# Attention jobs taken in pairs of an even and an odd head, with both score products back to back and the gate products between pairs in two pieces

## The chip, the cores and the metric

The kernel runs on one core of one Trainium2 chip. The metric is device time in microseconds (us), the median of three runs.

## The reference: one encoder layer

The input is 512 tokens of width 1024, in float32. The layer computes adaptive normalisation from a conditioning vector, one combined projection, two kinds of attention, a gated merge, an output projection, and then a mixture of 64 experts with top 8 routing. The part around the change is the token mixer:

```
proj = h @ w_in                       # q, k, v of 8 + 12 heads of width 64, and 2048 gate columns
o_a  = neighbourhood_attention(...)   # 8 heads on an 8 x 64 grid, windows 8 x 16, with a bias table
for g, (window, dilation) in enumerate(((128, 1), (512, 4), (2048, 16))):
    o_g, lse_g = dilated_window_attention(...)          # 4 heads for each group
w_den = softmax(stack(lses), axis=0)
o_b   = sum(w_den[..., None] * o_stack, axis=0)
gates = sigmoid(proj[..., dil_end:] + b_gate)
return (g_a * (o_a @ w_pa) + g_b * (o_b @ w_pb)) @ w_o
```

## The kernel before

Every engine has its own program, written out by hand, and semaphores tie them together; there is no scheduler. Up to about 260 us the q, k and v columns are projected. Each product is float32 split in a rounded high part and a low part, three products (w_hi by h_hi, w_hi by h_lo, w_lo by h_hi), so a unit of 128 output columns is 3 x 8 = 24 matmuls of 128x512 (L1576). The 16 gate units are left for the attention stage.

The attention stage is a list of 56 jobs (JOBS). Jobs 0 to 7 ("group", dilations 16 and 4) are one head each, over four diagonal tiles of 128x128. Jobs 8 to 23 ("band", dilation 1) and 24 to 55 ("na", neighbourhood attention) are one head and one tile of 128 queries each, against the 2 or 3 key tiles near it, so 128x256 or 128x384 scores, 24 jobs of either width. Before, the four query tiles of a head follow one another. Heads are 64 wide: an even head's q and k lie in partitions 0 to 63, an odd head's in 64 to 127.

One job goes around four engines:
- TensorE, scores (L1656): q by k, contraction over 64 partitions, into one of two banks (job number modulo 2). Every float32 matmul runs as two passes, each with a weight load.
- VectorE, biased_scores (L1128): adds the bias, negates, scales, and takes the row minimum.
- ScalarE, exponential (L809 for groups, L816 otherwise) into prob, one of two buffers, so exponential i waits for the transposes of job i-2.
- TensorE, transposes (L1668); VectorE, transposed_out (L1140), the copy to SBUF; TensorE, values (L1683), into one bank of two for a head; VectorE, head_out (L1154, or L1150 and L1151), which empties the head's bank.

TensorE's program fills the gaps with gate products. filled(steps) says how many of the 384 gate matmuls are done after so many jobs: 3 for each of the first eight, then 7 or 8.

Beside that, each gate unit m (weight columns of 512 KB) must be loaded by DMA, rounded by ScalarE (hi_part, L747), and its low part made by GpSimd (lo_part, L610) before TensorE's unit m. Both engines take this at the point of gates_by(job), some three jobs ahead of TensorE's need. In GpSimd's program it stands ahead of the bias of that job (L638 for na, L644 otherwise); in ScalarE's program it stands ahead of that job's exponential. GpSimd has three bias buffers. Bands have one bias for a head, the other kinds one for each job. VectorE also takes the seven pieces of combine, from position 38 on.

By filled and gates_by, lo_part of units 2 to 15 stands ahead of jobs 9, 12, 15, 18, 21, 24, 27, 30, 34, 37, 40, 43, 46 and 49. Both kernels have these numbers.

Once all 56 jobs are through, the heads are transposed, w_pb and half of w_pa are loaded, and the merge, the output projection and the experts follow, none of which the change touches.

Of the kernel before, what the change touches and what calls it, by code (L numbers as in the profile page):

```python
# [25 lines left out]
NT = S // P  # L26
# [4 lines left out]
NAH, WR, WC = 8, 8, 16  # L31
NG, GH = 3, 4
# [30 lines left out]
def jobs():  # L63


    out = [("group", g, h, None) for g in (2, 1) for h in range(GH)]
    out += [("band", 0, h, t) for h in range(GH) for t in range(NT)]
    out += [("na", 0, h, t) for h in range(NAH) for t in range(NT)]
    return out


JOBS = jobs()
HEAD_OF = []
BIAS_OF = []
_h = _b = -1
for _kind, _g, _hh, _t in JOBS:
    if _t in (None, 0):
        _h += 1
    if _kind != "band" or _t == 0:
        _b += 1  # L80
    HEAD_OF.append(_h)
    BIAS_OF.append(_b)
N_HEADS, N_BIAS = _h + 1, _b + 1


def filled(steps):
# [35 lines left out]
def build(nc, x, c, w_ada, b_ada, g_mix, w_in, b_gate, rpb, w_pa, w_pb, w_o, g_ffn, w_router, e_bias,  # L122
# [6 lines left out]
    with ExitStack() as ctx:  # L129
# [457 lines left out]
        def _(pool):  # L587
# [36 lines left out]
            for j, (kind, g, h, t) in enumerate(JOBS):  # L624
                while lo_done < min(gates_by(j), UNITS + GATE_UNITS):
                    lo_part(w_lo[lo_done % WSLOTS], w_full[lo_done % WSLOTS], w_hi[lo_done % WSLOTS], act_whi, lo_done + 1, pool_wlo)
                    lo_done += 1
                u = BIAS_OF[j]
                if u == done:
                    continue  # L630
                done = u
                if u >= 3:

                    pool.wait_ge(dve_ttr, last_of(BIAS_OF, u - 3) + 1)
                if kind == "na":
                    w = 16 * len(NEAR[t])
                    off = RPAD + 16 * NEAR[t][0] - 16 * t + h * RPBH
                    pool.tensor_tensor(bias[u % 3][:, 0:ROWS * w].rearrange("p (j r c) -> p j r c", r=ROWS, c=16),  # L638
                                       bview(bt8, off, [[16, w // 16], [RPBW, ROWS], [1, 16]]),
                                       bview(nmask[:, t, :], 0, [[16, w // 16], [0, ROWS], [1, 16]]),  # L640
                                       ALU.add).then_inc(pool_bias, 1)
                else:
                    w = 384 if kind == "band" else P
                    pool.tensor_scalar(bias[u % 3][:, 0:w], dist[g][:, 0:w], -SLOPES[g * GH + h] / SCALE, None,  # L644
                                       ALU.mult).then_inc(pool_bias, 1)
# [286 lines left out]
        def _(dve):  # L932
# [209 lines left out]
            def head_out(i):  # L1142
                kind, g, h, t = JOBS[i]
                u = HEAD_OF[i]
                if t is not None and t != NT - 1:
                    return
                dve.wait_ge(pe_pv, i + 1)
                src = ps_o[u % 2][:, 0:NT * HD].rearrange("p (n d) -> p n d", n=NT)
                if kind == "na":
                    link(dve.reciprocal(rz_na[:, h, :], z_na[:, h, :]))  # L1150
                    dve.tensor_tensor(o_na[:, :, HD * h:HD * h + HD], src,  # L1151
                                      bview(rz_na[:, h, :], 0, [[1, NT], [0, HD]]), ALU.mult).then_inc(dve_o, 1)
                else:
                    dve.tensor_copy(og[g][:, :, HD * h:HD * h + HD], src).then_inc(dve_o, 1)  # L1154
# [32 lines left out]
                        link(ins)  # L1187

            dve.wait_ge(act_bt, 7)
            for i in range(NJ + 2):  # L1190
                if i < NJ:
                    biased_scores(i)
                if 1 <= i <= NJ:
                    transposed_out(i - 1)
                if i >= 2:
                    head_out(i - 2)
                if COMBINE <= i < COMBINE + 14 and (i - COMBINE) % 2 == 0:
                    combine((i - COMBINE) // 2)

            for k in range(2):  # L1200
# [315 lines left out]
        def _(pe):  # L1516
# [128 lines left out]
            def scores(i):  # L1645
                kind, g, h, t = JOBS[i]
                q, k, p0, _ = heads(kind, g, h)
                q, k = q[p0:p0 + HD, :], k[p0:p0 + HD, :]
                if i >= 2:

                    pe.wait_ge(dve_ttr, i - 1)
                dst = ps_s[i % 2]
                for q_tile in (range(NT) if t is None else [t]):
                    k0, w = (q_tile, 1) if t is None else (NEAR[t][0], len(NEAR[t]))
                    c0 = P * q_tile if t is None else 0
                    mm = pe.matmul(dst[:, c0:c0 + P * w], q[:, P * q_tile:P * q_tile + P],  # L1656
                                   k[:, P * k0:P * (k0 + w)], start=True, stop=True)
                mm.then_inc(pe_s, 1)
# [29 lines left out]
            pe.wait_ge(act_vout, V_UNITS // 2)  # L1688
            pe.wait_ge(dve_vout, V_UNITS // 2)
            pe.wait_ge(dve_mod, 3)  # L1690
            for i in range(NJ + 2):
                if i < NJ:
                    scores(i)
                    gate_products(filled(i + 1))
                if 1 <= i <= NJ:
                    transposes(i - 1)
                if i >= 2:
                    values(i - 2)
            gate_products(3 * KD * GATE_UNITS)


# [282 lines left out]
```

## Time and profile before

| | us |
|---|---|
| median of three runs | 1476.72 |
| lowest and highest | 1466.37, 1482.48 |
| the profiled execution, first to last instruction | 1483.2 |
| of it the attention stage, first score to last value matmul | about 202 |
| of it the experts, 635 to 1400 us | 765 |

The runs differ among themselves by about 1%. The profile is of one execution, and its span is 0.4% above the median; durations below are of that execution.

### The profile page before, as it was taken

The numbers are of one execution on the slowest core, as the hardware profiler recorded it, in microseconds if no ns is written. First come the engines' busy times: TensorE is split into PE (matmuls) and PEld (weight loads), VectorE is DVE, ScalarE is ACT, GpSimd is POOL, SyncE is SP. The second block draws the span as 40 slices with busy tenths as digits, with TensorE's granted clock in tenths as the row PEclk, the third lists the DMA queues.
The fourth block names the chain that finished last, engine by engine and source line by source line (L and its number), as shares of the span: only waits on it lengthen the run. The fifth ranks groups of instructions, "written<-read, shape, count | busy, mean of one in ns | idle before, by whom it ended". The sixth has DMA issues, their size and how long they took to land.

```text
span 1483.2 us, 15177 instructions
## 1 busy us (share of the span) xinstructions
PE 1359.6 (92%) x4910; PEld 792.9 (53%) x4911; DVE 597.2 (40%) x1426; ACT 331.2 (22%) x729; POOL 304.3 (21%) x261
## 2 busy tenths in 40 slices
PE   0499999999999999899999999999999999999752
PEld 0477787877775445445555455555555555454321
DVE  3745511433353325635333333333333333333257
ACT  2222223333331022111122211222112221112101
POOL 0333633133452000111111111111111111111100
PEclk9699999699999999999999999999999999999977
DMA  9757623013115234358888787877889888887094
GB/s 200 262 194 245 200 85 95 18 45 101 54 33 224 107 130 165 130 195 322 322 316 316 293 307 306 313 303 289 307 325 341 323 314 336 325 325 270 23 355 154
DMA packets 117403, 332.60 MB, mean 224 GB/s; under 512 B 18259, under 2 KB 66930, under 8 KB 88562
## 3 DMA queue, kind: packets, MB, share of 16 engines
q1 hardware_dynamic: 98064, 296.65, 53.4%
q0 software_dynamic: 19008, 33.60, 7.3%
q10 hardware_dynamic: 290, 1.82, 0.9%
q8 instruction: 24, 0.39, 0.1%
q14 instruction: 17, 0.14, 0.0%
HBM read 327.77 MB, written 39.89 MB: 248 GB/s over the span
## 4 chain that ended last, share of the span: by engine, by line
PE 86%; DVE 6%; DMA 5%; ACT 1%; issue 1%; SPq 0%; POOL 0%; POOLq 0%; DVEq 0%
PE bank L1862 31%; PE bank L1576 17%; PE bank L1882 16%; PE bank L1850 4%; PE bank L1761 4%; PE bank L1656 3%; DMA arena<-in_w_ada 3%; PE bank L1683 2%; DVE arena L1498 2%; PE bank L1724 2%; PE bank L1668 1%; PE bank L1788 1%; PE bank L1870 1%; DMA arena<-pair_dram 1%; PE bank L1727 1%; PE bank L1772 1%
## 5 line engine op out<-in xcount | busy, mean ns | idle before, releaser
L1862 PE MATMUL bank<-arena 128*128 128x512 f32 x1056 | 463.7, 592 | 1.4 <-DVE arena L1349 1.4
L1862 PEld LDWEIGHTS bank<-arena 128*128 128x128 f32 x1056 | 200.6, 190 | 254.3 <-issue 254.3
L1882 PE MATMUL bank<-arena 128*128 128x512 f32 x528 | 244.4, 606 | 1.8 <-DVE arena L1399 1.8
L676 POOL DMA_INDIRECT arena<-xn_dram,idx_t x66 | 67.2, 1018 | 651.3 <-DVE idx_t L1381 494.7
L874 ACT ACTIVATE arena<-bank,modc,a 128x128 f32<-128x128 f32 x264 | 99.5, 458 | 451.6 <-PE bank L1850 451.6
L610 POOL TENSOR_TENSOR w_lo<-arena,w_hi 128x1024 fp32r<-128x1024 f32 x46 | 119.2, 2593 | 253.2 <-ACT w_hi L747 253.2
L1576 PE MATMUL bank<-h_hi,w_hi 128*128 128x512 f32 x368 | 150.7, 409 | 2.3 <-DVE h_lo L1054 1.2
L1882 PEld LDWEIGHTS bank<-arena 128*128 128x128 f32 x528 | 95.5, 191 | 98.0 <-issue 96.7
L1576 PE MATMUL bank<-h_hi,w_lo 128*128 128x512 f32 x368 | 147.6, 401 | 0.0
L1576 PE MATMUL bank<-h_lo,w_hi 128*128 128x512 f32 x368 | 147.5, 401 | 0.0
L1399 DVE COPY arena<-bank 128x256 f32<-128x256 f32 x66 | 28.0, 424 | 292.3 <-PE bank L1870 292.3
L1386 DVE TENSOR_SCALAR arena<-bank,a,modc 128x128 f32<-128x128 f32 x264 | 90.0, 403 | 30.2 <-PE bank L1850 30.2
L684 POOL DMA_INDIRECT pair_dram<-arena,idx_r x66 | 67.7, 1026 | 164.1 <-DVE arena L1407 159.5
L1576 PEld LDWEIGHTS bank<-h_hi,w_hi 128*128 128x128 f32 x368 | 70.3, 191 | 25.5 <-issue 9.6
L1576 PEld LDWEIGHTS bank<-h_hi,w_lo 128*128 128x128 f32 x368 | 70.3, 191 | 21.4 <-issue 7.0
L1576 PEld LDWEIGHTS bank<-h_lo,w_hi 128*128 128x128 f32 x368 | 70.6, 192 | 19.8 <-issue 6.9
L747 ACT CAST w_hi<-arena 128x1024 fp32r<-128x1024 f32 x46 | 48.1, 1045 | 141.1 <-DMA arena<-in_w_in 141.1
L888 ACT ACTIVATE arena<-bank,info 128x512 f32<-128x512 f32 x66 | 45.4, 687 | 152.4 <-PE bank L1882 152.4
L1850 PE MATMUL bank<-ident,arena 128*128 128x128 f32 x528 | 69.9, 275 | 1.8 <-DVE arena L1343 1.8
L1406 DVE TENSOR_SCALAR idx_r<-info 128x1 uint32 (+1 forms) x66 | 10.2, 154 | 142.1 <-PE bank L1882 142.1
L1850 PEld LDWEIGHTS bank<-ident,arena 128*128 128x128 f32 x528 | 64.8, 194 | 2.4 <-DVE arena L1343 1.9
L1063 DVE COPY arena<-bank 128x512 f32<-128x512 f32 x15 | 12.8, 852 | 117.0 <-PE bank L1576 117.0
(261 smaller groups left out, 1342.9 us busy)
## 6 DMA issues: line engine op xcount, KB each, us to landing
arena<-in_we_gate SPq DMA_DIRECT2D x66, 1024.0 KB, 8.5
arena<-in_we_up SPq DMA_DIRECT2D x66, 1024.0 KB, 11.0
arena<-in_we_down SPq DMA_DIRECT2D x66, 1024.0 KB, 5.7
arena<-in_w_ada SPq DMA_DIRECT2D x24, 1024.0 KB, 7.1
arena<-in_w_in SPq DMA_DIRECT2D x46, 512.0 KB, 4.2
arena<-pair_dram SPq DMA_DIRECT2D x8, 2048.0 KB, 19.6
arena<-in_x SPq DMA_DIRECT2D x2, 2048.0 KB, 23.2
arena<-in_w_o SPq DMA_DIRECT2D x1, 4096.0 KB, 17.2
```

Source lines behind the costliest of these rows:

```text
L610: pool.tensor_tensor(lo, full, hi.bitcast(F32), ALU.subtract).then_inc(done, 1)
L676: pool.indirect_dma_start(xg[k], None, xn_dram, bass.IndirectOffsetOnAxis(ap=idx_t[:, k, :], axis=0), bounds_check=last_token, oob_is_err= ...
L684: pool.indirect_dma_start(pair_dram, bass.IndirectOffsetOnAxis(ap=idx_r[:, k, :], axis=0), ysb[k], None, bounds_check=last_pair, oob_is_er ...
L747: act.copy(w_hi[u % WSLOTS], w_full[u % WSLOTS]).then_inc(act_whi, 1)
L874: ins = act.activation(hTs[b][:, k, :], bank[0][:, P * k:P * k + P], ACT.Identity, bias=modc[:, 3, k:k + 1], scale=a2[:, k:k + 1])
L888: act.activation(ysb[k][:, 0:512], bank[4][:, :], ACT.Copy, scale=w).then_inc(act_y, 1)
L1386: ins = dve.tensor_scalar(hTs[b][:, k, :], bank[1][:, P * (k - 4):P * (k - 3)], a2[:, k:k + 1], modc[:, 3, k:k + 1], ALU.mult, ALU.add)
L1576: mm = pe.matmul(ps_proj[u % 2][:, :], w[u % WSLOTS][:, P * k:P * k + P], h[:, k, :], start=(i == 0), stop=(i == 3 * KD - 1))
L1761: mm = pe.matmul(bank[4 + u % 4][:, :], merged[:, k, P * n:P * n + P], wo[:, k, 512 * i:512 * i + 512], start=(k == 0), stop=(k == KD - 1))
L1850: mm = pe.transpose(bank[k // 4][:, P * (k % 4):P * (k % 4) + P], src, ident[:])
L1862: mm = pe.matmul(bank[2 + b][:, :], hTs[b][:, j, :], wgu[k][:, :, j, :], start=(j == 0), stop=(j == KD - 1))
L1882: mm = pe.matmul(bank[4 + i][:, :], aT[k % 2][:, j, :], wd[k][:, j, 512 * i:512 * i + 512], start=(j == 0), stop=(j == 1))
```

## The change

The job list interleaves an even and an odd head: (h, t), (h+1, t), then the next t. The tables of heads and of biases are built from the list. TensorE's loop goes in steps of two jobs: both score products, the gate products up to filled(i+1), both jobs' transposes of the pair before, the gate products up to filled(i+2), both jobs' values. VectorE's loop goes in steps of two as well: biased_scores twice, transposed_out twice for the pair before, head_out twice for the pair before that. The loops of ScalarE, GpSimd and SyncE still go job by job, and no buffer is added.

```
-    out += [("band", 0, h, t) for h in range(GH) for t in range(NT)]
-    out += [("na", 0, h, t) for h in range(NAH) for t in range(NT)]
+    out += [("band", 0, h + o, t) for h in range(0, GH, 2) for t in range(NT) for o in range(2)]
+    out += [("na", 0, h + o, t) for h in range(0, NAH, 2) for t in range(NT) for o in range(2)]
...
+HEADS = list(dict.fromkeys(job[:3] for job in JOBS))
+BIASES = list(dict.fromkeys(job[:3] if job[0] == "band" else job for job in JOBS))
+HEAD_OF = [HEADS.index(job[:3]) for job in JOBS]
+BIAS_OF = [BIASES.index(job[:3] if job[0] == "band" else job) for job in JOBS]
...
-            for i in range(NJ + 2):
+            for i in range(0, NJ + 4, 2):
                 if i < NJ:
                     biased_scores(i)
-                if 1 <= i <= NJ:
+                    biased_scores(i + 1)
+                if 2 <= i <= NJ:
+                    transposed_out(i - 2)
                     transposed_out(i - 1)
-                if i >= 2:
-                    head_out(i - 2)
-                if COMBINE <= i < COMBINE + 14 and (i - COMBINE) % 2 == 0:
+                if i >= 4:
+                    head_out(i - 4)
+                    head_out(i - 3)
+                if COMBINE <= i < COMBINE + 14:
                     combine((i - COMBINE) // 2)
...
-            for i in range(NJ + 2):
+            for i in range(0, NJ + 2, 2):
                 if i < NJ:
                     scores(i)
+                    scores(i + 1)
                     gate_products(filled(i + 1))
-                if 1 <= i <= NJ:
+                if i >= 2:
+                    transposes(i - 2)
                     transposes(i - 1)
+                if i < NJ:
+                    gate_products(filled(i + 2))
                 if i >= 2:
                     values(i - 2)
+                    values(i - 1)
```

TensorE, na jobs, before. L1656 is scores, L1576 a gate product, L1668 a transpose, L1683 values.

```order
L1576 MATMUL bank<-h_hi,w_hi_56 128x512 [waits act_gate,pool_wlo]
L1668 MATMUL bank<-ident,arena 128x128 [waits dve_pt,act_exp]
L1668 MATMUL bank<-ident,arena 128x128
L1683 MATMUL bank<-arena 128x64 [waits dve_pt]
L1683 MATMUL bank<-arena 128x64
L1656 MATMUL bank<-arena 128x384 [waits dve_ttr]
L1576 MATMUL bank<-h_lo,w_hi_56 128x512
```

TensorE, na jobs, the changed kernel: from a pair's scores (L1653) to the transposes (L1665) of the pair before.

```order
L1653 MATMUL bank<-arena 128x384 [waits dve_ttr] x2
L1573 MATMUL bank<-h_hi,w_lo_51 128x512
L1573 MATMUL bank<-h_hi,w_hi_54 128x512
L1573 MATMUL bank<-h_lo,w_hi_54 128x512
L1573 MATMUL bank<-h_hi,w_lo_51 128x512
L1573 MATMUL bank<-h_hi,w_hi_54 128x512
L1573 MATMUL bank<-h_lo,w_hi_54 128x512
L1573 MATMUL bank<-h_hi,w_lo_51 128x512
L1665 MATMUL bank<-ident,arena 128x128 [waits dve_pt,act_exp]
L1665 MATMUL bank<-ident,arena 128x128
L1665 MATMUL bank<-ident,arena 128x128 [waits dve_pt,act_exp]
L1665 MATMUL bank<-ident,arena 128x128
```

A score matmul now stands next to another one, and between a job's transposes and its values there is one piece of 7 or 8 gate products, where before there were the rest of two steps.

VectorE, the first na jobs (24 to 26), before. L1128 is biased_scores (the second row of each reads the accumulator), L1140 the copy of transposes.

```order
L1128 ISA arena,nm_na<-bank,arena 128x256 [waits act_exp,pool_bias,pe_s]
L1128 ISA nm_na 128x1
L1140 COPY arena<-bank 128x256 [waits pe_pv,pe_t]
L1128 ISA arena,nm_na<-bank,arena 128x384 [waits act_exp,pool_bias,pe_s]
L1128 ISA nm_na 128x1
L1140 COPY arena<-bank 128x256 [waits pe_pv,pe_t]
L1154 COPY arena<-bank 128x4x64 [waits pe_pv]
```

VectorE, na jobs 26 and 27 of the changed kernel, with the copies of jobs 24 and 25 and the head copies behind them.

```order
L1122 ISA arena,nm_na<-bank,arena 128x384 [waits act_exp,pool_bias,pe_s]
L1122 ISA nm_na 128x1
L1122 ISA arena,nm_na<-bank,arena 128x384 [waits act_exp,pool_bias,pe_s]
L1122 ISA nm_na 128x1
L1134 COPY arena<-bank 128x256 [waits pe_pv,pe_t] x2
L1148 COPY arena<-bank 128x4x64 [waits pe_pv] x2
```

The copy of job i-2 stood ahead of biased_scores of job i; it now stands behind biased_scores of jobs i and i+1.

GpSimd, the changed kernel, from job 24 on: L632 is the bias of an na job, L604 is lo_part.

```order
L632 TENSOR_TENSOR arena<-arena,nmask 128x256 [waits dve_ttr] x2
L632 TENSOR_TENSOR arena<-arena,nmask 128x384 [waits dve_ttr]
L604 TENSOR_TENSOR w_lo_53<-arena,w_hi_56 128x1024 [waits act_whi]
L632 TENSOR_TENSOR arena<-arena,nmask 128x384 [waits dve_ttr] x3
```

The place of lo_part is what it was, between the biases of jobs 26 and 27; jobs 26 and 27 are now one pair.

## Rows read from the trace of the kernel before

**Rows 1.** The page: the span, and busy time by engine.
```profile
span 1483.2 us, 15177 instructions
PE 1359.6 (92%) x4910; PEld 792.9 (53%) x4911; DVE 597.2 (40%) x1426; ACT 331.2 (22%) x729; POOL 304.3 (21%) x261
```

**Rows 2.** Stretches: us, PE, PEld, DVE, ACT, POOL busy, PEclk, DMA share, GB/s.
```profile
259.80:294.70 34.90, 34.90 (x165) 29.71 (x165) 14.43 (x76) 12.70 (x62) 6.15 (x7) 0.66 0.01 3
294.70:461.40 166.70, 166.63 (x830) 124.35 (x830) 65.29 (x185) 53.62 (x131) 70.36 (x69) 1.00 0.19 55
```

**Rows 3.** Waits in 257 to 461 us: who for whom, total us, times, longest.
```profile
POOL w_lo L610 <- ACT w_hi L747: 94.7, 14, 9.8
...
DVE arena L1128 <- POOL arena L638: 20.1, 9, 3.0
```

**Rows 4.** Chain that ended last, 405 to 425 us: start, us, what.
```profile
410.44 0.84 PE bank L1656 x2
411.27 2.05 PE bank L1576 x8
413.32 0.22 PE bank L1668 x2
413.54 0.39 PE bank L1683 x4
...
417.55 0.63 PE bank L1656 x2
418.17 1.82 PE bank L1576 x7
```

**Rows 5.** Chain that ended last, groups, 282 to 296 us.
```profile
281.46 1.58 PE bank L1576 x3
...
289.28 0.89 PE bank L1576 x3
...
290.61 0.84 PE bank L1683 x8
```

**Rows 6.** Timeline 359.5 to 365.3 us: jobs 26 and 27 on ScalarE, GpSimd, VectorE.
```profile
359.62 0.62 ACT L816 ACTIVATE arena<-arena,nm_na 128x384 f32<-128x384 f32 x1 [2.56 <-DVE nm_na L1128]
...
360.24 1.03 ACT L747 CAST w_hi<-arena 128x1024 fp32r<-128x1024 f32 x1
...
361.35 2.37 POOL L610 TENSOR_TENSOR w_lo<-arena,w_hi 128x1024 fp32r<-128x1024 f32 x1 [6.01 <-ACT w_hi L747]
...
364.50 0.42 DVE L1128 CUSTOM_DVE_ANT_0 arena<-bank,arena 128x256 f32<-128x256 f32 x1 [2.53 <-POOL arena L638]
```

**Rows 7.** VectorE by form, 294.7 to 461.4 us: xcount, busy us, mean ns, idle before.
```profile
L1128 DVE CUSTOM_DVE_ANT_0 arena<-bank,arena 128x384 f32<-128x384 f32 x24 | 13.4, 557 | 22.0 <-POOL arena L638 11.9 <-PE bank L1656 9.9
L1140 DVE COPY arena<-bank 128x384 f32<-128x384 f32 x24 | 13.4, 556 | 29.0 <-PE bank L1668 28.9
L1140 DVE COPY arena<-bank 128x256 f32<-128x256 f32 x24 | 10.2, 424 | 28.8 <-PE bank L1668 28.8
```

**Rows 8.** Timeline 295 to 313 us: job 8's exponential, unit 2, group copies, a band's bias.
```profile
295.84 0.51 ACT L816 ACTIVATE arena<-arena 128x256 f32<-128x256 f32 x1 [0.65 <-DVE arena L1128]
...
297.87 0.69 DVE L1140 COPY arena<-bank 128x512 f32<-128x512 f32 x1 [2.07 <-PE bank L1668]
298.03 2.37 POOL L610 TENSOR_TENSOR w_lo<-arena,w_hi 128x1024 fp32r<-128x1024 f32 x1 [9.79 <-ACT w_hi L747]
...
298.71 0.42 DVE L1154 COPY arena<-bank 128x256 f32<-128x256 f32 x1
...
311.06 1.18 POOL L644 TENSOR_SCALAR arena<-dist 128x384 f32<-128x384 f32 x1
```

**Rows 9.** TensorE after 175 us, and two clock stretches: the sixth figure is PEclk.
```profile
177.32 0.20 PE L1608 MATMUL bank<-ident,bg_rows 16*128 16x16 f32 x1 [2.16 <-issue]
...
178.40:181.80 3.40, 3.40 (x12) 2.22 (x10) 0.00 (x0) 1.04 (x1) 2.35 (x2) 0.50 0.07 18
260.30:284.10 23.80, 23.80 (x88) 19.78 (x86) 7.76 (x46) 8.22 (x40) 4.97 (x6) 0.50 0.00 1
```

More of the change, by code:

```diff
@@ L66, in jobs @@
     out = [("group", g, h, None) for g in (2, 1) for h in range(GH)]
-    out += [("band", 0, h, t) for h in range(GH) for t in range(NT)]
-    out += [("na", 0, h, t) for h in range(NAH) for t in range(NT)]
+    out += [("band", 0, h + o, t) for h in range(0, GH, 2) for t in range(NT) for o in range(2)]
+    out += [("na", 0, h + o, t) for h in range(0, NAH, 2) for t in range(NT) for o in range(2)]
     return out
 JOBS = jobs()
[L73 to L83, printed above, removed]
+HEADS = list(dict.fromkeys(job[:3] for job in JOBS))
+BIASES = list(dict.fromkeys(job[:3] if job[0] == "band" else job for job in JOBS))
+HEAD_OF = [HEADS.index(job[:3]) for job in JOBS]
+BIAS_OF = [BIASES.index(job[:3] if job[0] == "band" else job) for job in JOBS]
+N_HEADS, N_BIAS = len(HEADS), len(BIASES)
 def filled(steps):
@@ L628, in _ @@
                 u = BIAS_OF[j]
-                if u == done:
+                if u <= done:
                     continue
```

## The prediction

> **What bounds the kernel now.** I read the page first, then the stretches, the waits of the attention stage, its chain, and last the timeline around one late bias. The page gives TensorE 92% of the span and no other engine more than 40% [rows 1]. In the attention stage it is fuller still: 34.9 of 34.9 us while the eight group jobs run, 166.6 of 166.7 us in bands and na [rows 2]. So this stage is as long as TensorE's own work, and whatever is saved there is saved in the time, as long as nobody else becomes late. The clock is a second thing to see: the groups ran at 0.66 on average, 23.8 us of them at 0.50, which is 1.2 GHz; from there on it is 1.00 [rows 2, 9].
>
> The waits show what is hidden at present. GpSimd waits 94.7 us for ScalarE's cast, 14 times, and VectorE waits 20.1 us for GpSimd's bias [rows 3]. TensorE hardly notices: its transposes come a whole step later. This is cover, and the change alters cover, so I price both.
>
> **What a pair saves on TensorE.** On the chain a 384 wide score takes 0.84 us and a 256 wide one 0.63 [rows 4]. The difference, 0.21, is what 128 columns cost in two passes; 384 columns then stream for 0.63 and 0.21 is overhead. The product behind it pays as well: eight products take 2.05 and seven 1.82, so one is 0.23, eight are 1.84, and the first of them costs 0.21 extra. One visit to the 64-partition products costs 0.42 beyond streaming. There are 56 visits, and 28 afterwards: 28 x 0.42 = **11.8 us saved**.
>
> The two jobs of a pair use different halves of the rows and different banks, so they may also overlap. In program order they stand as A1, A2, B1, B2 (two passes each). If starts stay in order, only A2 and B1 can run side by side: at most 0.315 in each of the 12 wide pairs, 0.21 in each of the 12 narrow ones, 0.107 in 4 group pairs, 6.7 in all. No overlap at all is the other bound, 0. B1 must also load its weights, 0.11, the spacing of value matmuls (0.84 less 0.39 for four of them) [rows 4, 5]. If that waits for A2's start, what is left is 12 x 0.205 + 12 x 0.10 = **3.7 us saved**, which I take; it lies in the middle.
>
> The values lose a little. Four value matmuls take 0.39 where 4 x 0.11 would be 0.45: the first one's weight load hides behind the transpose ahead [rows 4]. The second job of a pair follows values, so it pays 0.06 to 0.11: 28 x 0.08 = **2.2 us added**. Cutting the gate products in two I cost at nothing: products go over into transposes without an extra piece now (0.22 for two transposes [rows 4]); the other way round, transposes ahead of products, is not in these rows, and I bound it at 0 to 0.1 for each pair, 0 to 3 us in all, and take 0. No DMA is issued at another place: SyncE's loads wait for units and heads, whose order along the stage is what it was.
>
> **What the pairs make late.** VectorE takes its work in the order written. It now does biased_scores(i) and biased_scores(i+1) before it copies the transposes of i-2, and TensorE has only one gate piece (7 or 8 x 0.23) between those transposes and values(i-2). If the bias of job i+1 is late, the copies behind it are late, and TensorE stands.
>
> Five biases are late by construction: lo_part stands in front of the bias of the odd job of a pair for jobs 9, 27, 37, 43 and 49 (15 and 21 are bands without a bias of their own). lo_part needs ScalarE's cast, the cast stands behind the exponential of the even job, and this exponential waits for the transposes of i-2, since prob has two buffers. So the chain cannot start before the pair's transposes. Its length is in the trace: exponential of 26 at 359.62, cast at 360.24, lo_part at 361.35, bias, biased_scores of 27 at 364.50, so 4.88 us [rows 6]. Counted from the end of transposes(i-2), and with 0.6 or 0.45 for biased_scores with its accumulator read and 0.56 or 0.42 for a copy [rows 7]:
> - Pair 26, 27: 4.88 + 0.6 + 0.42 = 5.9. Job 24 opens a head, so it also waits for the copy of 25 and a head copy, 0.42 each: 6.7. Due at 0.22 (transposes of 25) + 8 x 0.23 = 2.06. Wait 4.7.
> - Pair 36, 37: 4.88 + 0.6 + 0.56 = 6.0, due at 0.33 + 7 x 0.23 = 1.9. Wait 4.1.
> - Pair 42, 43: 4.88 + 0.6 + 0.42 + 0.42 + 0.6 (head with its reciprocal, estimated from the 0.42 copy) = 6.9, due at 2.06. Wait 4.9.
> - Pair 48, 49: 4.88 + 0.45 + 0.42 = 5.75, due at 1.8. Wait 3.9.
> - Pair 8, 9: from the exponential at 295.84 to the end of lo_part at 300.40 are 4.56; band bias 1.18, scores 0.45, two group copies 0.69, a head copy 0.42 make 8.0 [rows 8]. Due at 0.44 + 8 x 0.23 = 2.3. Wait 5.7.
>
> Together **23.3 us added**. For the even positions (24, 30, 34, 40, 46) the chain starts with the odd exponential of the pair before, a step of 6 to 7 us earlier, and is nearly covered: I count 1.5 for pair 34, 35, which opens a head. Where pairs of groups run at full clock, four biased_scores for each job, two copies and two head copies come to about 5.3 us after a pair's first score against 4.4 on TensorE: 0.9 each for two pairs. The last two pairs have no scores behind them as cover, 0.5 each. That is **4 us added**; the bounds are 0 and 8.
>
> **The clock.** After 2.16 us without work ahead of 177.32 the clock stood at 0.50 for 3.4 us, and in the groups it stayed there for 23.8 us [rows 9]. The five waits are twice as long. At 0.50 three products take 1.58 instead of 0.89 [rows 5], so 44% of such a stretch is lost: 5 x 3.4 x 0.44 = **7.5 us added**. Bounds: 0, if work piles up just right, and 15, if each stretch is twice as long. The slow stretch of the groups may end earlier or later than now; 23.8 x 0.44 = 10 us are at stake there, which I enter as 0, with 6 to either side.
>
> **Sum.** -11.8 - 3.7 + 2.2 + 23.3 + 4 + 7.5 = +21.5 us on a span of 1483.2. The span is 0.4% over the median of 1476.7, which changes nothing in a difference of this size: 1476.7 + 21.5 = 1498, 1.5% slower.
>
> The page TensorEngine Tiling (Array Packing) of the Trainium skill, under Key Properties, says that a change of the tiling mode drains TensorE while a change of tile within a mode does not. The 0.42 of a visit agrees with the first half; by the second the pair keeps the saving of 11.8, and without it the sum would be +33 before any loss of overlap.
>
> **Rivals.**
> - *Both jobs run fully side by side.* Then a pair streams like one job: 12 x 0.63 + 12 x 0.42 + 4 x 0.85 = 16 us saved instead of 3.7, and the result is +9, 1486, no difference that can be told. For it: separate halves and banks. Against it: A2 needs the rows that A1 is streaming through, and B1 stands behind A2 in the program. By the page TensorE: Matmul & The Clock Gate of the Trainium skill (Part 3, Packing small matmuls) matmuls in different row groups start some 4 ns apart but always in program order; the packed span would give this rival, the order speaks for mine. Chance 0.10.
> - *The late bias stays hidden (the other side).* If the chain from the exponential to the copy fitted behind TensorE's work, as its like does now (20.1 us of waits on VectorE cost TensorE nothing [rows 3]), the waits and the clock would drop out: -11.8 - 3.7 + 2.2 + 1 = -12, 1464; with full overlap -24, 1452. The point that decides is the time from transposes(i-2) to values(i-2): 2 us are there, 5.8 to 8 needed. Chance 0.08.
> - *No lasting fall of the clock, and the groups recover sooner:* +21.5 - 7.5 - 6 = +8, 1485. Chance 0.12.
> - *The pair isn't cheaper.* If moving from one half to the other costs what leaving them costs, 11.8 and 3.7 are gone: +37, 1514. No score in the trace follows one in the other half, so no row excludes it. Chance 0.12.
> - *The clock stays low for 20 us after a wait or two,* as in the groups: 10 us more, 1508 to 1518. Chance 0.10.
> - My forecast: 0.48.
>
> **How the numbers follow.** A measurement of this kernel tells about 1% from nothing, 15 us, judging by its three runs. Faster by over 1% needs the hidden bias together with good overlap: 0.06. Within 1%: the first and third rival, most of the second, and the low edge of my own: 0.26. Slower by over 1%: 0.68. The range must take in the first rival and both ends of the clock, less the run's own 0.5%, and reach to the cases at 1514 and 1518: 1476 to 1522.
>
> **What would show it.** In the profile after: TensorE's waits for VectorE's copy or head copy (L1134, L1148) of 4 to 6 us at five places, each behind a wait of VectorE for GpSimd's bias; the clock at 0.50 right after some of them; a score pair of 384 columns at 1.0 to 1.3 us on the chain instead of 1.68; the first product after scores paying its extra 28 times. I am wrong if TensorE stays at 100% from 294 us on, or if the attention stage is shorter than 202 us.

## The result, and the profile after

The changed kernel takes 1492.78 us (median of 4 runs, 1489.92 to 1497.48) against 1473.24 for the kernel before (4 runs, 1466.37 to 1482.48): 1.0118 times as long, 95% interval 1.0081 to 1.0154. It is slower by 19.5 us; forecast were 21.5 more, at 1498. The total is close, but by luck: the overlap of two jobs' scores was put some 10 us too small, the profiled execution of the kernel before lay some 12 us above its usual runs, and the two offset each other.

The page of the changed kernel: span, busy time by engine, TensorE's busy tenths and its clock. They answer to [rows 1]. (In the changed kernel L1653 is scores, L1573 a gate product, L1665 a transpose, L1680 values, L1122 biased scores, L1134 the copy of transposes, L1145 and L1148 head copies, L604 the low part, L741 the cast, L632 and L638 the biases.)
```profile
span 1489.6 us, 15177 instructions
PE 1341.4 (90%) x4910; PEld 784.6 (53%) x4911; DVE 588.1 (39%) x1426; ACT 328.8 (22%) x729; POOL 301.1 (20%) x261
PE   0499999898888999899999999999999999999853
PEclk9999999899989999999999999999999999999977
```
TensorE does less, 1341.4 us where it was 1359.6, and the span is longer. The holes lie in the attention stage, which TensorE had filled before [rows 2].

Stretches of the changed kernel, with the columns of [rows 2]: the group jobs, the rest of the stage, and three stretches at half clock.
```profile
257.60:281.85 24.25, 22.91 (x162) 19.63 (x162) 12.39 (x74) 12.75 (x64) 6.12 (x7) 0.93 0.05 15
281.85:472.40 190.55, 164.76 (x841) 129.01 (x840) 58.98 (x187) 52.17 (x127) 68.99 (x69) 0.89 0.17 52
274.20:277.60 3.40, 3.40 (x17) 2.78 (x17) 1.86 (x16) 0.00 (x0) 0.00 (x0) 0.50 0.00 0
356.10:362.90 6.80, 5.53 (x17) 3.98 (x18) 2.50 (x10) 1.28 (x3) 1.24 (x2) 0.50 0.13 30
420.90:431.10 10.20, 7.89 (x25) 5.85 (x26) 4.43 (x13) 1.28 (x3) 2.06 (x3) 0.50 0.00 0
```
The stage takes 214.8 us (24.25 and 190.55), where it took 202.7 (259.8 to 462.5). In the second stretch TensorE is idle for 25.8 of 190.55 us. The clock has changed places: 3.4 us at 0.50 in the groups, where [rows 9] had 23.8, and 40.8 us in five stretches behind them, where there was none. Two of the five are shown.

Who made TensorE wait: its timeline, each row a value matmul, the wait and its releaser in brackets.
```profile
292.97 0.45 PE L1680 MATMUL bank<-arena 128*128 128x64 f32 x1 [5.74 <-DVE arena L1148]
...
357.37 0.87 PE L1680 MATMUL bank<-arena 128*128 128x64 f32 x3 [4.84 <-DVE arena L1148]
...
385.61 0.41 PE L1680 MATMUL bank<-arena 128*128 128x64 f32 x2 [1.18 <-DVE arena L1145]
...
396.27 0.32 PE L1680 MATMUL bank<-arena 128*128 128x64 f32 x1 [4.33 <-DVE arena L1134]
...
423.21 0.45 PE L1680 MATMUL bank<-arena 128*128 128x64 f32 x1 [5.28 <-DVE arena L1145]
...
449.44 0.47 PE L1680 MATMUL bank<-arena 128*128 128x64 f32 x1 [3.81 <-DVE arena L1134]
```
Five waits of 24.0 us in sum, at the five late biases; the row at 385.61 is a smaller one, at pair 34, 35. What made the second of them, pair 26 and 27, is to be read as in [rows 6]:
```profile
350.57 0.62 ACT L810 ACTIVATE arena<-arena,nm_na 128x384 f32<-128x384 f32 x1 [4.09 <-PE bank L1665]
...
351.18 1.03 ACT L741 CAST w_hi<-arena 128x1024 fp32r<-128x1024 f32 x1
...
352.29 2.34 POOL L604 TENSOR_TENSOR w_lo<-arena,w_hi 128x1024 fp32r<-128x1024 f32 x1 [7.16 <-ACT w_hi L741]
...
354.59 2.75 POOL L632 TENSOR_TENSOR arena<-arena,nmask 128x384 f32<-128x384 f32 x3
...
355.66 0.56 DVE L1122 CUSTOM_DVE_ANT_0 arena<-bank,arena 128x384 f32<-128x384 f32 x1 [6.83 <-issue]
...
356.14 0.75 DVE L1134 COPY arena<-bank 128x256 f32<-128x256 f32 x2
...
356.81 0.74 DVE L1148 COPY arena<-bank 128x256 f32<-128x256 f32 x2
```
Exponential, cast, low part, bias, biased scores of job 27, and only then the copies and head copies on which TensorE waits. From 350.57 to the first copy at 356.14 are 5.6 us, without a gap of more than 0.13.

Waits in the stage, 257 to 472 us: who for whom, total us, times, longest (for [rows 3]).
```profile
POOL w_lo L604 <- ACT w_hi L741: 121.0, 14, 16.3
...
PEld bank L1680 <- DVE arena L1134: 31.1, 11, 6.1
...
DVE arena L1122 <- POOL arena L632: 17.7, 4, 5.4
...
PE bank L1680 <- DVE arena L1148: 11.9, 4, 5.7
...
PE bank L1680 <- DVE arena L1134: 8.8, 4, 4.3
```
VectorE waits for GpSimd's biases about as long as before (17.7 for L632 and 4.3 for L638, where it was 20.1 and 2.8), five times instead of ten and twice as long each. The waits of TensorE for VectorE's copies (L1680) are new; the kernel before has none of them.

Last the pieces of a pair on the chain, for [rows 4]: start, us, what.
```profile
322.31 0.84 PE bank L1680 x8
323.15 0.84 PE bank L1653 x4
323.99 2.05 PE bank L1573 x8
326.04 0.44 PE bank L1665 x4
326.48 1.63 PE bank L1573 x7
```
The four passes of two jobs' scores take 0.84, which is what the two passes of *one* took before. Narrow pairs take 0.63, again one job's time. The first product behind scores still pays its 0.21 (2.05 for eight), the products behind transposes pay nothing extra (1.63 for seven).

### The profile page after: what moved, and what is told of

Its sections match the earlier page's. It is cut to its first block, busy times and chain, and to the rows that moved or that the text cites. A ratio compares the mean times of both kernels' runs of the same rounds, so it can differ in the third digit from the quotient of the medians.

```text
span 1489.6 us, 15177 instructions
## 1 busy us (share of the span) xinstructions
PE 1341.4 (90%) x4910; PEld 784.6 (53%) x4911; DVE 588.1 (39%) x1426; ACT 328.8 (22%) x729; POOL 301.1 (20%) x261
## 4 chain that ended last, share of the span: by engine, by line
PE 84%; DVE 6%; DMA 5%; issue 2%; ACT 1%; POOL 1%; SPq 0%; DVEq 0%; POOLq 0%; ACTq 0%
PE bank L1864 30%; PE bank L1884 16%; PE bank L1573 16%; PE bank L1852 4%; PE bank L1763 4%; DMA arena<-in_w_ada 3%; PE bank L1680 3%; DVE arena L1495 2%; PE bank L1653 2%; PE bank L1726 2%; PE bank L1774 1%; PE bank L1872 1%; PE bank L1790 1%; DMA arena<-pair_dram 1%; PE bank L1729 1%
## 5 line engine op out<-in xcount | busy, mean ns | idle before, releaser
L604 POOL TENSOR_TENSOR w_lo<-arena,w_hi 128x1024 fp32r<-128x1024 f32 x46 | 117.2, 2550 | 279.2 <-ACT w_hi L741 279.2
L1573 PE MATMUL bank<-h_hi,w_hi 128*128 128x512 f32 x368 | 151.4, 412 | 2.3 <-DVE h_lo L1048 1.2
L1573 PE MATMUL bank<-h_lo,w_hi 128*128 128x512 f32 x368 | 149.4, 406 | 0.0
L1573 PE MATMUL bank<-h_hi,w_lo 128*128 128x512 f32 x368 | 148.9, 405 | 0.0
L1573 PEld LDWEIGHTS bank<-h_hi,w_hi 128*128 128x128 f32 x368 | 71.5, 194 | 21.6 <-issue 5.2
L1573 PEld LDWEIGHTS bank<-h_lo,w_hi 128*128 128x128 f32 x368 | 71.7, 195 | 19.0 <-issue 5.6
L1573 PEld LDWEIGHTS bank<-h_hi,w_lo 128*128 128x128 f32 x368 | 71.4, 194 | 18.4 <-issue 4.0
L741 ACT CAST w_hi<-arena 128x1024 fp32r<-128x1024 f32 x46 | 48.1, 1045 | 142.3 <-DMA arena<-in_w_in 142.3
L1122 DVE CUSTOM_DVE_ANT_0 arena<-bank,arena 128x128 f32<-128x128 f32 (+2 forms) x80 | 29.8, 409 | 115.6 <-issue 47.0
L1680 PE MATMUL bank<-arena 128*128 128x64 f32 x304 | 42.8, 295 | 27.1 <-DVE arena L1148 11.9
## 6 DMA issues: line engine op xcount, KB each, us to landing
arena<-in_w_o SPq DMA_DIRECT2D x1, 4096.0 KB, 17.1
```

What stands on the lines that cost most here:

```text
L604: pool.tensor_tensor(lo, full, hi.bitcast(F32), ALU.subtract).then_inc(done, 1)
L741: act.copy(w_hi[u % WSLOTS], w_full[u % WSLOTS]).then_inc(act_whi, 1)
L1573: mm = pe.matmul(ps_proj[u % 2][:, :], w[u % WSLOTS][:, P * k:P * k + P], h[:, k, :], start=(i == 0), stop=(i == 3 * KD - 1))
L1680: mm = pe.matmul(ps_o[u % 2][:, HD * q:HD * q + HD], pT[i % 2][:, c0:c0 + P], vbuf[:, kt, f:f + HD], start=(j == 0), stop=(j == len(near) ...
```

## The experiments

All are edits of the changed kernel (e5 and e11: of the kernel before). The median is set against that of the kernel before on the same chip. "Stage" is the attention stage in the profiled execution, with TensorE's waits in it and its time at 0.50. The sentences under the experiments compare medians as they stand. The runs were made on several chips, on which the kernel before has medians of 1473.2 to 1479.0, so differences from the changed kernel are sure to a few us only: by the ratios, e1 is 33 us below it, e4 41 and e7 14, and e8 is 43 above it.

| kernel | median us | before | ratio (95%) | stage | waits | at 0.50 |
|---|---|---|---|---|---|---|
| before | 1473.24 | | | 202.7 | 0 | 23.9 |
| changed | 1492.78 | 1473.24 | 1.0118 (1.0081 to 1.0154) | 214.8 | 27.1 | 44.4 |
| e1 | 1462.87 | 1478.99 | 0.9894 (0.9842 to 0.9947) | 186.0 | 7.0 | 20.5 |
| e2 | 1464.94 | 1478.99 | 0.9898 (0.9845 to 0.9951) | 191.0 | 2.8 | 13.7 |
| e3 | 1487.06 | 1478.99 | 1.0062 (1.0032 to 1.0093) | 209.1 | 20.6 | 30.7 |
| e4 | 1454.10 | 1478.99 | 0.9839 (0.9785 to 0.9892) | 176.1 | 3.6 | 6.8 |
| e5 | 1472.13 | 1473.55 | 0.9994 (0.9973 to 1.0015) | 202.7 | 0 | 23.9 |
| e6 | 1449.80 | 1473.55 | 0.9846 (0.9812 to 0.9881) | 169.2 | 0.8 | 3.4 |
| e7 | 1476.46 | 1473.55 | 1.0022 (0.9997 to 1.0048) | 193.2 | 12.5 | 17.1 |
| e8 | 1532.77 | 1473.55 | 1.0412 (1.0374 to 1.0449) | 254.0 | 47.8 | 78.5 |
| e9 | 1457.99 | 1478.69 | 0.9863 (0.9818 to 0.9908) | 175.9 | 3.6 | 3.4 |
| e10 | 1466.61 | 1478.69 | 0.9909 (0.9878 to 0.9940) | 186.1 | 1.3 | 6.8 |

**e1: ScalarE's casts and GpSimd's low parts moved ahead of the even job.** Both go by gates_by. No low part stands between the biases of a pair any more.
```diff
         def gates_by(step):
-            return UNITS + filled(step + 3) // (3 * KD) + 1
+            return UNITS + filled((step | 1) + 3) // (3 * KD) + 1
```


> The changed kernel with one number altered: ScalarE's cast and GpSimd's low part of a gate unit are taken at the even job of a pair, never between the two. Theory (late bias of the odd job makes TensorE stand five times, and those waits pull the clock down): the five waits of 3.8 to 5.7 us shrink to 0 to 1.5, and the stretches at half clock behind them go, so some 22 us of waits and 15 of clock: about 1455 us. Rival 1 (the half-clock stretches come from the denser mix of small products, not from the waits): only 22 us, about 1471. Rival 2 (VectorE is late whatever the bias does): no change, 1492.

29.9 us less than the changed kernel: the waits, with the half clock behind them, are what made it slow. It came out between the two expectations. Three of the five places keep a shorter wait, 1.98, 0.98 and 1.60 us, where the low part now stands ahead of the even job's bias; e4, which keeps it behind the odd job's, has none there. And 20.5 us at half clock are left.

**e2: e1 with two tiles of the same head in a pair.** Both jobs of a band or na pair then read the same half of the rows.
```diff
-    out += [("band", 0, h + o, t) for h in range(0, GH, 2) for t in range(NT) for o in range(2)]
-    out += [("na", 0, h + o, t) for h in range(0, NAH, 2) for t in range(NT) for o in range(2)]
+    out += [("band", 0, h, t) for h in range(GH) for t in range(NT)]
+    out += [("na", 0, h, t) for h in range(NAH) for t in range(NT)]
```


> As e1_cast_even, but the job list of before: pairs are two query tiles of one head, so both score products of a pair lie in the same row half. It undoes the even and odd head alone. Theory (score products of the two halves stream at the same time, all of it): 12 x 0.63 + 12 x 0.42 = 12.6 us slower than e1. If the pair only saved the visit's overhead, no difference from e1. Group jobs still pair an even and an odd head.

Only 2.1 us more than e1. Its stage is 5.0 longer, though with 4.2 less in waits and 6.8 less at half clock. Without its waits and what half clock costs (the price is worked out below) it is 12.4 longer, as the theory wanted, but the order of jobs moved the waits as well, and why was not looked into; e10 repeats the question where hardly any wait is left.

**e3: e1 with both gate pieces behind the scores,** none between transposes and values.
```diff
                     scores(i + 1)
-                    gate_products(filled(i + 1))
+                    gate_products(filled(i + 2))
```


> As e1_cast_even, but all gate products of a pair stand in one piece ahead of the transposes, so nothing stands between transposes and values. Theory (the second piece hides VectorE's copies): a wait of 0.6 to 1.0 us in each of some 27 pairs, 16 to 27 us slower than e1. Rival (the copies are quick enough, and the longer piece ahead of the transposes gives the late bias more cover): within 5 us of e1.

24.2 us more than e1: the second piece is cover that hides VectorE's copies. 13.6 us of it are more waits, and 10.2 us more stand at half clock; the other 5 to 6 us are not accounted for. The waits of e3, in the stage, and a step of its chain:
```profile
PEld bank L1680 <- DVE arena L1134: 27.2, 28, 2.8
```
```profile
330.79 3.64 PE bank L1573 x15
334.43 0.23 PE bank L1665 x2
...
335.03 0.41 DVE arena L1134
...
335.44 0.34 DVE arena L1148
...
335.92 1.08 PE bank L1680 x8
```
All 28 pairs wait. The copies stand on the chain, with nothing of TensorE's own between its transposes and its values.

**e4: the changed kernel with the low part behind the bias where an odd job has a new bias.** At the even jobs all stays as it was.
```diff
+                late = j % 2 and BIAS_OF[j] > done
+                if not late:
                     while lo_done < min(gates_by(j), UNITS + GATE_UNITS):
                         lo_part(...)
...
                     pool.tensor_scalar(bias[u % 3][:, 0:w], ...)
+                if late:
+                    while lo_done < min(gates_by(j), UNITS + GATE_UNITS):
+                        lo_part(...)
```


> The changed kernel with GpSimd's program alone altered: where a low part stood ahead of the bias of an odd job, it stands behind that bias. ScalarE's cast stays where it is. Theory (it is the bias behind the low part that is late, not the cast by itself): the five waits go as in e1, 1450 to 1460 us. Rival (the cast between the two exponentials costs by itself, through ScalarE): waits of 1 us or more stay at the five places and the time stays above 1475.

38.7 us less than the changed kernel, and faster than the kernel before. From 264 us to the end of the stage TensorE is busy for 165.59 of 169.20 us, all at full clock:
```profile
257.10:433.20 176.10, 172.46 (x1000) 138.88 (x1000) 71.45 (x261) 64.74 (x191) 75.84 (x76) 0.98 0.20 59
264.00:433.20 169.20, 165.59 (x974) 133.24 (x973) 69.60 (x245) 61.55 (x175) 74.78 (x74) 1.00 0.20 60
```
The place of one operation on GpSimd, an engine 20% busy, is the whole difference from the changed kernel. It is moved at the five places and at a sixth, job 5 in the groups (unit 1); there the edit took no wait away, since both kernels have two of 0.67 us in the groups. This also leaves the even jobs' biases in time, which e1 had made late.

**e5: the kernel before, its low parts moved in the same manner.** This asks whether the move is worth something without pairs. It is made at every job from 8 on that has a new bias, even or odd.
```diff
+                late = j >= 8 and BIAS_OF[j] != done
```
The rest of the edit is e4's.

> The kernel before, with GpSimd's low part moved behind the bias of its job from job 8 on, the same kind of edit as e4, and nothing of the change. A control: VectorE's 20 us of waits for late biases should go, but TensorE never stood for them, so the time should not move (within 0.5%). If it gets faster by 1% or more, part of e4's gain has nothing to do with pairs.

No difference (0.9994, 0.9973 to 1.0015). VectorE's wait for the bias went, and TensorE had never waited:
```profile
259.30:461.90 202.60, 202.53 (x1000) 154.93 (x1000) 81.93 (x261) 67.00 (x191) 76.47 (x76) 0.94 0.16 47
```

**e6: e4, head copies first in VectorE's step, and the groups' score products alternating between the heads of a pair, tile by tile.**
```diff
             for i in range(0, NJ + 4, 2):
+                if i >= 4:
+                    head_out(i - 4)
+                    head_out(i - 3)
                 if i < NJ:
                     biased_scores(i)
...
+                for q_tile in range(NT):
+                    for o in range(2):
+                        kind, g, h, t = JOBS[i + o]
...
+                        last[o] = pe.matmul(ps_s[(i + o) % 2][:, c0:c0 + P * w], ...)
```


> e4 with two more edits: the group jobs' score products alternate between the two heads tile by tile, so all of them can stream in twos (now only about half do), and VectorE empties the finished heads before a pair's biased scores instead of behind the copies. Theory: 4 x 0.56 = 2.2 us from the groups and some 2 us of the remaining waits for head copies; 1449 to 1451. Rival: the group stretch merely waits longer for ScalarE or VectorE, 1454.

The lowest median, 1449.80, 23.8 us below the kernel before on its chip. That it beats e4 is not shown: its ratio is 0.9846 and e4's 0.9839, though its stage is 6.9 us shorter. Both jobs' scores now wait for both banks. (From here on L1659 or L1663 is scores, L1579 a gate product, L1671 a transpose, L1686 values.) Its stage, and its chain in the groups:
```profile
259.70:428.90 169.20, 168.32 (x1000) 135.04 (x1000) 72.75 (x261) 64.73 (x191) 75.97 (x76) 0.99 0.21 61
```
```profile
269.49 1.09 PE bank L1663 x16
270.58 0.89 PE bank L1579 x3
```
Sixteen passes of a group pair in 1.09. In the changed kernel, head after head, they take 1.64:
```profile
266.79 1.64 PE bank L1653 x16
268.43 0.91 PE bank L1573 x3
```

**e7: the changed kernel with the copies ahead of the second bias.** GpSimd stays as it was.
```diff
                     biased_scores(i)
-                    biased_scores(i + 1)
...
                     head_out(i - 4)
                     head_out(i - 3)
+                if i < NJ:
+                    biased_scores(i + 1)
```


> The changed kernel with VectorE's order alone altered: first job's biased scores, then the two copies and the head copies, then the second job's biased scores. The biases stay as late as they are. Theory (TensorE stands because the copies are queued behind the late second job): the waits of 4 to 6 us ahead of the values go, but the second job's scores are read so late that the next pair's second score product waits about 2 us at the same five places; in all 8 to 12 us of waits instead of 27, 1465 to 1480. Rival (order on VectorE doesn't matter, the bias must come anyway): 1490 or more.

16.3 us less than the changed kernel. The low parts are as late as ever, but no copy is queued behind them. What is late next is the following pair's score product, which needs the bank that biased_scores(i+1) empties:
```profile
PE bank L1654 <- DVE nm_na L1122: 8.1, 4, 2.3
...
PEld bank L1681 <- DVE arena L1134: 4.5, 5, 1.3
```
Five waits of 1.5 to 2.3, four of them in the first row, where there were five of 3.8 to 5.7.

**e8: the opposite of e1, all ten low parts between the biases of a pair.**
```diff
-            return UNITS + filled(step + 3) // (3 * KD) + 1
+            return UNITS + filled((step - 1 | 1) + 3) // (3 * KD) + 1
```


> The changed kernel with the casts and low parts of the even jobs moved to the odd job of the same pair, so that they too stand between the two jobs: units 7, 9, 10, 12 and 14 get a late odd bias besides those of 2, 8, 11, 13 and 15. It doubles the suspected cost. Theory: five more waits of 4 to 5.5 us, and a stretch at half clock behind each: 25 to 40 us slower than the changed kernel, 1518 to 1533. Rival (the waits belong to the odd positions' other work, not to the low part): under 5 us slower.

40.0 us more than the changed kernel, at the upper end of what the doubled cost should give: ten waits of 3.8 to 5.75 us, 46.1 of the 47.8 in the table, and 78.5 us at half clock.
```profile
256.40:510.40 254.00, 206.17 (x1000) 160.16 (x1000) 71.51 (x261) 65.39 (x191) 74.93 (x76) 0.85 0.14 41
```

**e9: e4 with the group heads in the order 0, 2, 1, 3,** so that both jobs of a group pair use the same half of the rows.
```diff
-    out = [("group", g, h, None) for g in (2, 1) for h in range(GH)]
+    out = [("group", g, h, None) for g in (2, 1) for h in (0, 2, 1, 3)]
```


> e4 with the group jobs' heads in the order 0, 2, 1, 3, so that both heads of a group pair lie in the same row half; bands and na as in e4. It asks why the groups' stretch at half clock is 3 to 7 us in all paired kernels and 24 us before. Theory (score products that stream in twos bring the clock up): the stretch is 20 us or more again, and with the lost overlap, 4 x 0.5, the time is 8 to 12 us above e4. Rival (pairing as such, fewer visits, or the moment at which the stage begins): the stretch stays at 3 to 7 us and only 2 us are lost.

The theory was that overlapping halves hold the groups' clock up, and asked for 20 us or more at half clock here. It fell: in the profiled execution the groups run at full clock from end to end without any overlap. By the ratios e9 takes 3.5 us more than e4; 2 us of lost overlap were expected.
```profile
260.70:286.00 25.30, 23.94 (x167) 20.73 (x168) 13.10 (x77) 12.75 (x64) 7.34 (x8) 1.00 0.09 25
```

**e10: e4 with e2's job list,** to measure the overlap where hardly a wait is left.
```diff
-    out += [("band", 0, h + o, t) for h in range(0, GH, 2) for t in range(NT) for o in range(2)]
+    out += [("band", 0, h, t) for h in range(GH) for t in range(NT)]
```
na likewise.

> e4 with the job list of before for bands and na: a pair is two query tiles of one head, both score products in the same row half. e2 asked this on top of e1, where waits differed; here none are left. Theory (in a pair of an even and an odd head all four passes stream in twos): 12 x 0.63 + 12 x 0.42 = 12.6 us above e4, 1467. If only passes A2 and B1 overlapped, 3.7 to 6.3 us above e4.

12.5 us more than e4 by the medians, 10.3 by the ratios. The same stretch of the chain, 380 to 392 us, first of e4 and then of e10:
```profile
383.08 0.63 PE bank L1659 x4
...
388.65 0.84 PE bank L1659 x4
389.50 2.05 PE bank L1579 x8
```
```profile
382.18 1.27 PE bank L1659 x4
383.45 2.02 PE bank L1579 x8
...
388.93 1.27 PE bank L1659 x4
```
Each pair of e10 is a 384 wide and a 256 wide job, since the four tiles of a head have 2, 3, 3 and 2 key tiles near them:
```profile
L1659 PE MATMUL bank<-arena x4: 376/430/587, 382.1 to 383.1; 64*128 64x384 f32 x2, 64*128 64x256 f32 x2
```
Together in the same half the two take 1.27. Apart, each with its own visit, they took 0.84 and 0.63, 1.47 in sum [rows 4]. So a pair saves 0.20 in the scores by staying among the 64-row products, and 0.21 more because only one product behind scores pays extra. In e4 a pair is two wide jobs at 0.84 or two narrow ones at 0.63, 0.735 on average, so the halves running side by side save another 0.53 for each pair, 12.8 us in 24 pairs where 12.6 were expected. Over the stage, less waits and half clock, e10's work is 181.7 us and e4's 169.4, 12.3 apart.

**e11 and e12: each kernel profiled once more, unchanged.**

> The kernel before once more, for a second profile: its profiled execution has a span of 1483.2, about 12 us above the median time of its runs, and the span difference to the changed kernel is 6.4 us where the medians differ by 19.5. Theory (executions of the kernel before differ in how long TensorE stays at half clock in the groups and at the start): if this execution is faster, its stretches at half clock are shorter, by 2 us for each us of time. Rival: the clock stretches are the same 24 us in the groups, and a difference, if any, lies in the start.

> The changed kernel once more, for a second profile. Theory: the five waits of 3.8 to 5.8 us stand at the same places, to 0.3 us, and each is followed by a stretch at half clock; the groups again have 3 to 7 us at half clock before the first long wait, so that this belongs to the paired program and not to one execution.

The changed kernel repeats itself: five waits of 5.72, 4.84, 4.33, 5.27 and 3.81, a stage of 215.7, 47.8 us at 0.50, time 1497.03. The kernel before doesn't quite: time 1481.23, span 1479.5, 13.7 us at 0.50 in the groups where it had 23.9.
```profile
259.60:457.50 197.90, 197.79 (x1000) 150.90 (x1000) 80.09 (x261) 66.89 (x191) 76.47 (x76) 0.97 0.17 49
```
The other execution of it on that chip had a span of 1468.5. e5, which is as fast as the kernel before, shows the same: its profiled execution has a span of 1482.2 and 23.9 us at half clock in the groups, its nine others 1466.3 to 1476.3. So the three profiled executions of kernels without pairs lie some 8 to 12 us above the median of the others, while that of the changed kernel (1489.6) stands among its own (1488.2 to 1495.0).

## Why the forecast came out

For the terms I need the price of half clock. The two profiles of the kernel before run the same instructions without a wait; 202.7 less 197.9 us for 23.9 less 13.3 us at 0.50 (0.4 of the 13.7 lie ahead of the stage) is 0.45 of such a stretch, the pieces of [rows 5] gave 0.44, and I take 0.46 of the time in which TensorE works at 0.50. The stage without waits and without that loss is 191.7 us in both profiles before, 170.2 and 170.1 after. Pairing saves about 21.5 us of TensorE's work.

| step | forecast | measured | from |
|---|---|---|---|
| visits, 28 fewer | -11.8 | -11.8 | 1.27 for a wide and a narrow job in one half, not 1.47 (e10); the extra 0.21 behind scores once, not twice |
| the two halves side by side | -3.7 | **-13.8** | 12 x 0.63, 12 x 0.42, 4 x 0.31; e10 gives 12.8 for the first two |
| values of the second job | +2.2 | +1.4 | 0.84 for 2 x 0.39, 1.28 for 2 x 0.62 |
| products cut in two | 0 | 0 | 1.63 for seven behind transposes |
| five late biases | +23.3 | +24.0 | the five waits |
| small waits | +4 | +3.1 | .67, .67, 1.18, .32, .30 |
| clock | +7.5 | **+6.4** | about +15.8 behind the waits (34.5 of the 40.8 us at 0.50 are work), -9.4 in the groups |
| sum in the stage | +21.5 | +9.3 | the stage grew by 12.1 |

Of the stage's 12.1 us the terms leave 2.8 without a place. The overlap is summed from pieces of the chain, and the work saved, 21.5, is 2.7 less than the 24.2 that the pieces give; where these went is not known.

**What held.** The chain of the late bias held link by link, at the five places named: 5.7, 4.7, 4.1, 4.9 and 3.9 were forecast, 5.74, 4.84, 4.33, 5.28 and 3.81 measured. e1, e4 and e7 take it away in three manners and win 29.9, 38.7 and 16.3 us; e8 doubles it and loses 40.0. It takes the pairs to make the low part cost anything: in the kernel before, where a job's copy stands behind one biased_scores and not two, moving it changes nothing (e5). The small waits were at the places named and somewhat shorter: 1.18 for 1.5 at pair 34, 35, 0.67 for 0.9 in the groups, 0.3 for 0.5 at the end.

**What failed.** The step that was mis-sized is the overlap. I took the program order A1, A2, B1, B2 as the order of starts, bounded the gain at 6.7 us, and entered 3.7; it is about 13.8, beyond the bound. A pair of 384 wide jobs, for which I named 1.0 to 1.3 us as the sign, takes 0.84. That was the first rival's mechanism, given 0.10. The one row with all four score passes of such a pair: duration least, median and most, then first and last start.
```profile
L1653 PE MATMUL bank<-arena x4: 482/534/587, 328.9 to 329.3; 64*128 64x384 f32 x4
```
Four passes of about 0.5 within 0.9 us. Their starts are 328.873 and 328.879, then 329.299 and 329.306. Each job signals once, with its last pass, and the last two carry the signals, so the first two are A1 and B1. B1 starts 6 ns after A1, and 420 ns *ahead* of A2, which stands before it in the program. My second reason, B1's weight load, fell with it: the load goes early too.

The clock was wrong in both its parts, in opposite directions. Behind the five waits it stays at 0.50 for 6.8 to 10.2 us, not 3.4. I had bounded the cost at 15 us, with each stretch twice as long; it is about 15.8. In the groups, entered as 0 with 6 to either side, 20.5 us of half clock are gone, worth 9.4. e9 rules out the overlap as the reason; pairs as such, or the shorter stretches between products that come with them, remain. What decides it was not found: in pairs the groups have 0 us at half clock in e7 and e9, 3.4 and 6.8 in the two executions of the changed kernel, and 10.2 in e1 and e8.

**Why the total was still near.** By the measured terms the two profiled stages should differ by 9.3 us; they differ by 12.1, the spans by 6.4 (the lead-in and the end of the kernel before were 2.2 and 3.5 us longer in its profiled execution). The medians differ by 19.5. The 13 us between are almost all the profiled execution of the kernel before: its span is 1483.2, and a run at its median time of 1473.24 has a span of about 1471.4, since times are mostly some 2 us longer than spans. It was 12 us above its usual runs. I had set its span against a median time, called the difference 0.4% and said that this changes nothing in a difference of this size; it was more than half of the answer. So the forecast came near because errors offset each other: 10 us too little for the overlap, and a base that was slower than the kernel before usually is. That is luck, and the right total does not confirm the sum.

What makes its other runs faster is not shown. A candidate is the groups' half clock: without it the terms would be -24.2 + 24.0 + 3.1 + 15.8 = +18.7, near the 19.5 measured. For it speaks that all three profiled executions without pairs, with spans of 1479.5 and more, have such a stretch; against it that the mean clock doesn't order the runs (e5 has 0.972 at a span of 1482.2 and again at 1469.9). No execution at 1468 was profiled, so this stays open.

The other rivals: the bias did not stay hidden, and the time from transposes to values decides, as e3 shows from the other side (28 waits once the 1.8 us of cover are gone). The pair is cheaper. Of the third rival one half came true: the groups recovered sooner, but the clock did fall behind the waits. It stayed low for longer than I entered, without making 1508.

## To carry to other kernels

When two jobs are made neighbours on one engine, write down what every other in-order queue now holds between a result and the copy that passes it on. Here the pairing was worth about 22 us, and five operations in the wrong place on GpSimd cost more than that, 24 us of waits and some 16 of clock; moving them gave 0.9839 (e4) and, with head copies first and group tiles alternating, 0.9846 (e6) times the time before. And before a sum is made on one profiled execution, see how far it lies from the median of the runs: here it was 12 us, more than half the size of the effect, and terms that can vanish with it (a stretch at half clock) belong in the range.

## What the runs showed of the chip

- **Products in the two row halves start out of program order.** Over two passes a job, B1 starts 6 ns after A1. Over eight passes a job the first of B starts at 267.274, with A's fifth (267.268), 555 ns after A's first (266.719) and ahead of A's last three, and the pair takes 1.64 us; alternated tile by tile it takes 1.09 (e6), and in one half 1.98 (e9). In all four group pairs B starts with A's fifth pass, so the reach seems limited; other lengths were not tried. The Trainium skill, in TensorE: Matmul & The Clock Gate (Part 3, Packing small matmuls), says that matmuls start and end in program order. The spacing of a few ns agrees, 6 here; the order doesn't, and the measurement decides.
- **The price of entering and leaving 64-row products is 0.42 us, paid once for the two jobs of a pair**: 1.27 for a wide and a narrow job in one half, where 0.84 and 0.63 were needed apart (e10), and one product behind them that pays 0.21 extra instead of two. A change of half adds nothing that can be seen: a wide pair in both halves takes 0.84.
- **Around the end of a wait of 3.8 to 5.7 us the granted clock fell to 0.50 and stayed there for 6.8 to 10.2 us** in the changed kernel, most of it work (5.53 of 6.80 us and 7.89 of 10.20). Behind e7's waits of 1.5 to 2.3 there was less of it, 17.1 us in all against 44.4. The kernel before spends 13.7 or 23.9 us at 0.50 in its groups without any wait; in pairs with both gate pieces the groups have 0 (e7, e9) to 10.2 (e1, e8), in e3 13.7. What decides it was not found.
